# Expert gates as two products of one-hot rows with a high and a low gate row, started at tile 36, with one low half ahead of the first v product

### What does this kernel compute?

```python
def peer_ffn(h, w_query, sub_keys, expert_u, expert_v):
    b, l, d = h.shape
    t_count = b * l
    t = h.reshape(t_count, d)
    q = (t @ w_query).reshape(t_count, PEER_HEADS, 2, PEER_HALF)
    s = jnp.einsum('thpd,hpkd->thpk', q, sub_keys).astype(F32)
    s1, i1 = lax.top_k(s[:, :, 0], PEER_TOPK)
    s2, i2 = lax.top_k(s[:, :, 1], PEER_TOPK)
    ...
    top_s, pos = lax.top_k(cand_s, PEER_TOPK)
    idx = jnp.take_along_axis(cand_i, pos, axis=-1).reshape(t_count, PEER_HEADS * PEER_TOPK)
    gate = jax.nn.softmax(top_s, axis=-1).reshape(t_count, PEER_HEADS * PEER_TOPK).astype(h.dtype)
    ...
        act = jax.nn.gelu(jnp.einsum('pkd,pd->pk', expert_u[ib], tb), approximate=False) * gb
        return jnp.einsum('pk,pkd->pd', act, expert_v[ib])
```

### What was edited?

- The one-hot operands, until now full float32 in the scratch `R`, become an allocation of type float32r (`one`, three buffers) that shares its place with the scratch. The gate is split into a rounded high part `GH` and a remainder `GL`. Each token has two products in place of one: the one-hot matrix with high gates, and with low gates, added up in PSUM.
- VectorE builds a group with two comparisons and two multiplications over 128x512 each, in place of one such comparison and four fused compare-and-multiply instructions over 128x128.
- The gates start at tile 36 in both stages. They are spread at one and two groups per tile by turns (first stage, formerly three per tile), and at three groups in four tiles (second stage, formerly one per tile). By the formulas of the diff the last group moves from tile 100 to 123 in the first stage and from 115 to 123 in the second, and the fetch of the first activations and gates from tile 104 to 126, and from 119 to 126. The exponential of the gates comes at tile 32 in both.
- At the start of `peer_down` VectorE makes the low half of the first v tile alone, weights the first activations, and only then makes the other low halves. ScalarE's wait for the last three stores of activations moves behind its first v tile.

```diff
--- before.py
+++ after.py
@@ -1247,6 +1247,8 @@
             av = [pair(st, f"{name}av{i}", [128, w]) for i in range(2)]
 
             with ExitStack() as s1:
+                one = [alloc(s1, f"{name}one{i}", [128, 3, 4, 128], F32R) for i in range(3)]
+            with ExitStack() as s1:
                 R = alloc(s1, f"{name}R", [128, 14848 + 2064 * nt])
             Ag = [alloc(st, f"{name}Ag{i}", [128, 8, w]) for i in range(2)]
             Gg = [alloc(st, f"{name}Gg{i}", [128, w // 32, 8, 32]) for i in range(2)]
@@ -1257,7 +1259,7 @@
             norm_apply(name, h, a, z, spans)
             act.dma(R[:, 8192:10240], d["keys"][l]).then_inc(S("keys_loaded"), name, 16)
             groups = peer_groups(name, A, G, Ag, Gg)
-            peer_up(l, nt, name, h, A, G, R, ga, groups)
+            peer_up(l, nt, name, h, A, G, R, one, ga, groups)
             peer_down(l, nt, name, Ag, Gg, av, halves, groups, then, ada_late(st) if late else None)
 
     def peer_groups(name, A, G, Ag, Gg):
@@ -1272,7 +1274,7 @@
 
         return load
 
-    def peer_up(l, nt, name, h, A, G, R, ga, groups):
+    def peer_up(l, nt, name, h, A, G, R, one, ga, groups):
         s_keys, s_q, s_score, s_top = S("keys_loaded"), S("query_copied"), S("score_sum"), S("routed")
         s_pick, s_exp, s_turn = S("picked"), S("gate_exp"), S("route_turned")
         s_both, s_mm, s_put = S("gate_columns"), S("gates_product"), S("gates_put")
@@ -1288,13 +1290,13 @@
             return R[:, at_:at_ + n]
 
 
+
         first = scr(8192)
         Sc = first[:, 0:2048 * nt].rearrange("p (t n k) -> p t n k", t=nt, n=16)
         eqs = [first[:, 2048 * i:2048 * i + 2048].rearrange("p (h k a) -> p h k a", h=8, k=16) for i in range(4)]
-        one = [first[:, 1024 * i:1024 * i + 1024].rearrange("p (a t i) -> p a t i", a=2, t=4) for i in range(3)]
         second = scr(6656)
-        stage = [first[:, 4096:8192].rearrange("p (i t) -> p i t", t=32),
-                 second[:, 0:4096].rearrange("p (i t) -> p i t", t=32)]
+        row = [first[:, 4608 + 512 * i:5120 + 512 * i].rearrange("p (t i) -> p t i", t=4) for i in range(2)]
+        stage = [R[:, 5632 + 4096 * i:9728 + 4096 * i].rearrange("p (i t) -> p i t", t=32) for i in range(2)]
         keys = second[:, 0:2048]
         qs = [second[:, 2048 + w * i:2048 + w * i + w] for i in range(3)]
         Sr = second[:, 3584:4608].rearrange("p (t n k) -> p t n k", t=4, n=2)
@@ -1309,6 +1311,8 @@
         ap = [scr(128 * nt).rearrange("p (t h k) -> p t h k", t=nt, h=8) for _ in range(2)]
         sel = [scr(128 * nt).rearrange("p (t h k) -> p t h k", t=nt, h=8) for _ in range(2)]
         I1, I2, GA = scr(w), scr(w), scr(w)
+        GH, GL = (x.rearrange("p t h k -> p (t h k)") for x in ap)
+        GH = GH.bitcast(F32R)
         ssum = scr(8 * nt).rearrange("p (t h) -> p t h", t=nt)
         top = scr(8 * nt)
         ixu = ix.bitcast(U32)
@@ -1322,8 +1326,9 @@
         i_ps = bank[3][:, 0:128]
 
 
-        turn_at = 56 if nt == 4 else 50
-        many = {i: (3 if nt == 4 else 1) for i in range(turn_at + 2, 128)}
+        turn_at = 36
+        spread = (1, 2) if nt == 4 else (1, 1, 0, 1)
+        many = {i: spread[i % len(spread)] for i in range(turn_at + 2, 128)}
         behind, n_groups = {}, w // 4
         for i in range(turn_at + 2, 128):
             done = sum(len(x) for x in behind.values())
@@ -1358,7 +1363,9 @@
                 if g >= 3:
                     pe.wait_ge(s_put, (name, g - 3))
                 for t in range(4):
-                    op = pe.mm(bank[g % 3][:, t * 128:(t + 1) * 128], one[g % 3][:, 0, t], one[g % 3][:, 1, t], True, True)
+                    b = bank[g % 3][:, t * 128:(t + 1) * 128]
+                    pe.mm(b, one[g % 3][:, 0, t], one[g % 3][:, 1, t], True, False)
+                    op = pe.mm(b, one[g % 3][:, 0, t], one[g % 3][:, 2, t], False, True)
                 op.then_inc(s_mm, (name, g))
 
             for i in range(128):
@@ -1427,7 +1434,7 @@
                 if i >= 3:
                     act.wait_ge(s_spill[i % 3], (name, i - 3))
                 act.act(ga[i % 3][:, :], bank[4 + i % 4][:, 0:w], ACT.Gelu).then_inc(s_gelu, (name, i))
-                if i == 40 // (5 - nt):
+                if i == 32:
                     act.wait_ge(s_pick, (name, "shifted"))
                     act.act(tvf, tvf, ACT.Exp).then_inc(s_exp, name)
                 for g in behind.get(i - 1, ()):
@@ -1442,8 +1449,6 @@
                     groups(0)
                     groups(1)
             spill(127)
-            for j in range(125, 128):
-                act.wait_ge(s_spill[j % 3], (name, j))
 
         w8 = (slice(0, 8), slice(8, 16))
 
@@ -1534,17 +1539,25 @@
                 dve.wait_ge(s_turn, (name, i))
                 dve.cp(dst, bank[i][:, 0:w]).then_inc(s_pick, (name, "turned", i))
             four = (128, 4, 128)
+            dve.wait_ge(s_pick, (name, "turned", 2))
+            dve.cp(GH, GA).then_inc(s_pick, (name, "gate high"))
+            dve.wait_ge(s_pick, (name, "gate high"))
+            dve.tt(GL, GA, GH.bitcast(F32), SUB).then_inc(s_pick, (name, "gate low"))
             dve.wait_ge(s_iota, name)
-            dve.wait_ge(s_pick, (name, "turned", 2))
+            dve.wait_ge(s_pick, (name, "gate low"))
+
+            def columns_of(x, g):
+                return bc(x[:, 4 * g:4 * g + 4].unsqueeze(2), four)
+
             for g in range(w // 4):
                 o = one[g % 3]
+                dve.tt(row[g % 2], bc(i_ps.unsqueeze(1), four), columns_of(I1, g), ALU.is_equal).then_inc(s_pick, (name, "row", g))
                 if g >= 3:
                     dve.wait_ge(s_mm, (name, g - 3))
-                dve.tt(o[:, 0], bc(i_ps.unsqueeze(1), four), bc(I2[:, 4 * g:4 * g + 4].unsqueeze(2), four), ALU.is_equal)
-                for t in range(4):
-                    n = 4 * g + t
-                    op = dve.ts(o[:, 1, t], iota, I1[:, n:n + 1], GA[:, n:n + 1], ALU.is_equal, MUL)
-                op.then_inc(s_both, (name, g))
+                dve.tt(o[:, 0], bc(i_ps.unsqueeze(1), four), columns_of(I2, g), ALU.is_equal)
+                dve.wait_ge(s_pick, (name, "row", g))
+                dve.tt(o[:, 1], row[g % 2], columns_of(GH.bitcast(F32), g), MUL)
+                dve.tt(o[:, 2], row[g % 2], columns_of(GL, g), MUL).then_inc(s_both, (name, g))
 
         def low():
 
@@ -1560,6 +1573,7 @@
 
     def peer_down(l, nt, name, Ag, Gg, av, halves, groups, then, late):
         s_act, s_res = S("expert_act"), S("expert_added")
+        s_spill = [S(f"act_spilled{i}") for i in range(3)]
         after, b_sum = then
         s_ag = [S("act_loaded0"), S("act_loaded1")]
         s_gg = [S("gates_loaded0"), S("gates_loaded1")]
@@ -1590,6 +1604,9 @@
                 if late:
                     late[0](i)
                 k = i // 8
+                if i == 1:
+                    for j in range(125, 128):
+                        act.wait_ge(s_spill[j % 3], (name, j))
                 if i % 8 == 1 and 1 <= k < 15:
                     act.wait_ge(s_act, (name, "gated", 8 * k - 1))
                     groups(k + 1)
@@ -1614,8 +1631,9 @@
                 dve.wait_ge(s_act, (name, "hi", i))
                 dve.tt(p[1][:, :], x, p[0][:, :].bitcast(F32), SUB).then_inc(s_act, (name, i))
 
+            lo_to(v[0], v[0])
+            weigh(0)
             lo_to(v[0])
-            weigh(0)
             for i in range(128):
                 if i < 127:
                     weigh(i + 1)
```

### Where does the old version spend its time?

How to read it: one execution, slowest core, us unless ns; L and a number is a source line. 1 busy time by engine, 2 the same in 40 slices (tenths; PEclk the granted TensorE clock), 3 DMA queues, 4 the chain that set the end, 5 groups by cost and what they waited for, 6 DMA issues and landing times.

```text
span 4259.6 us, 58496 instructions
## 1 busy us (share of the span) xinstructions
PE 3909.2 (92%) x23644; PEld 3440.6 (81%) x23644; DVE 2502.5 (59%) x5025; ACT 1554.9 (37%) x2353; POOL 867.3 (20%) x404
## 2 busy tenths in 40 slices
PE   7997888899999998999999988899998999776799
PEld 4667777778888887788888876789998999755699
DVE  4554544479507883067766665592943777543475
ACT  2323333333235553221111134444663333432353
POOL 0003333034543333300000000287662000000000
PEclk8998888899999999999999998899999999875799
DMA  5330000123444556467776621257777877321255
GB/s 176 99 122 22 1 1 1 30 84 128 149 147 163 195 196 244 158 201 240 239 245 231 243 85 35 85 181 218 247 243 239 278 266 263 125 71 46 84 159 158
DMA packets 225595, 649.37 MB, mean 152 GB/s; under 512 B 20144, under 2 KB 89648, under 8 KB 217520
## 3 DMA queue, kind: packets, MB, share of 16 engines
q1 hardware_dynamic: 120448, 406.11, 30.3%
q10 hardware_dynamic: 104880, 239.53, 15.6%
HBM read 543.33 MB, written 101.71 MB: 151 GB/s over the span
## 4 chain that ended last, share of the span: by engine, by line
PE 85%; DVE 8%; ACT 4%; POOL 1%; ACTq 1%; DMA 1%; issue 1%; DVEq 0%; POOLq 0%
PE ps L130 84%; DVE g_b L77 2%; PE ps L133 2%; POOL lo L77 1%; ACTq L72 1%; ACT s_s L122 1%; ACT g_b L121 1%; DVE s_s L83 1%; DVE s_st L95 0%; DVE g_b L89 0%; DVE n_rs L98 0%; DVE lo L77 0%; ACT L121 0%; DMA pcA<-pcga 0%; DVE hn_r L98 0%
## 5 line engine op out<-in xcount | busy, mean ns | idle before, releaser
L125 ACT ACTIVATE hi<-ring 128x1024 fp32r<-128x1024 f32 x725 | 767.3, 1059 | 1040.5 <-PE ps L130 930.7
L77 POOL TENSOR_TENSOR lo<-ring,hi 128x1024 fp32r<-128x1024 f32 x288 | 723.2, 2514 | 1770.9 <-ACT hi L125 1770.8
L77 DVE TENSOR_TENSOR lo<-ring,hi 128x1024 fp32r<-128x1024 f32 x437 | 533.1, 1222 | 443.8 <-ACT hi L125 442.9
L130 PE MATMUL ps<-pahh,hi 128*128 128x512 f32 x1152 | 455.4, 395 | 18.8 <-POOL lo L77 11.8
L130 PE MATMUL ps<-pahl,hi 128*128 128x512 f32 x1152 | 450.2, 391 | 0.0
L130 PE MATMUL ps<-pahh,lo 128*128 128x512 f32 x1152 | 449.9, 391 | 0.0
L130 PE MATMUL ps<-pchh,hi 128*128 128x256 f32 x1152 | 337.0, 292 | 25.9 <-POOL lo L77 20.0
L130 PE MATMUL ps<-pchh,lo 128*128 128x256 f32 x1152 | 328.9, 286 | 0.0
L130 PE MATMUL ps<-pchl,hi 128*128 128x256 f32 x1152 | 328.9, 285 | 0.0
L130 PEld LDWEIGHTS ps<-pahh,hi 128*128 128x128 f32 x1152 | 217.6, 189 | 63.7 <-POOL lo L77 12.8
L77 POOL TENSOR_TENSOR g_b<-g_b,g_c 128x512 f32<-128x512 f32 x112 | 143.9, 1304 | 601.8 <-DVE g_b L89 496.4
(11 more groups left out here) (433 smaller groups left out, 9173.0 us busy)
## 6 DMA issues: line engine op xcount, KB each, us to landing
ring<-in_u SPq DMA_DIRECT2D x256, 512.0 KB, 3.7
ring<-in_v SPq DMA_DIRECT2D x256, 512.0 KB, 3.7
paA<-paga ACTq DMA_DIRECT2D x128, 256.0 KB, 2.4
paG<-paR ACTq DMA_DIRECT2D x16, 2048.0 KB, 8.6
paAg<-paA ACTq DMA_DIRECT2D x16, 2048.0 KB, 8.4
paGg<-paG ACTq DMA_DIRECT2D x16, 2048.0 KB, 16.6
late_w<-in_adat ACTq DMA_DIRECT2D x56, 512.0 KB, 3.9
ring<-in_ffn_up SPq DMA_DIRECT2D x44, 512.0 KB, 3.8
```

The lines of the kernel that those rows point to most:

```text
L77: return Op(self.e.tensor_tensor(out, a, b, op) if self.real else None)
L125: return Op(self.e.activation(out, a, ACT.Copy, scale=scale) if self.real else None)
L130: return Op(self.e.matmul(out, l, r, start=start, stop=stop, skip_group_check=skip) if self.real else None)
```

### What were the times without the change?

| | before |
|---|---|
| time, median of 3 runs | 4268.09 us (4260.17 to 4273.49) |
| profiled execution: its time | 4260.88 us |
| profiled execution: its span | 4259.6 us |
| mean granted TensorE clock | 0.941 of full speed |
| TensorE matmul busy (PE) | 3909.2 us, 92% of the span |
| VectorE busy (DVE) | 2502.5 us, 59% |
| ScalarE busy (ACT) | 1554.9 us, 37% |
| GpSimd busy (POOL) | 867.3 us, 20% |
| share of the chain that ended last: TensorE, VectorE, ScalarE | 85%, 8%, 4% |

### What did the forecast say?

The prediction took TensorE to bound the two expert stages. From 4268 us it added 7 for the gate products and took off 5 for the fetch, giving 4270 us, range 4192 to 4292.

### Faster or slower?

New time over old: 0.9978, so close to no change.

| | before | after |
|---|---|---|
| time, median of 20 runs | 4264.75 us | 4254.75 us |
| ratio, with its 95% interval | | 0.9978 (0.997 to 0.9985) |
| profiled execution: its span | 4259.6 us | 4250.2 us |
| mean granted TensorE clock | 0.941 | 0.942 |

A forecast was written before the change was run, and what follows sets the result against it.

The forecast's parts named there:

- The price of a gate product: Expert stages, TensorE: each of eight split-operand products per group, 128 columns wide, costs 0.112 us, a floor set by weight exchange.
- The sum of the products: Gate products of all 192 groups in both expert stages: 172 us against about 165 before, 7 us more.
- VectorE stays hidden: VectorE's four new passes at about 0.7 us, 4.2 us per tile of at least 5.4 us, stay hidden.
- The fetch, the step that failed: Fetch at tile 126: its blockage coincides with the wait for the first v product, 5 us back over both stages.
- Start and spread of the gates: Gates in the expert stages: the start from tile 36 stays hidden, with no time given to it.
- The strongest way to the other side: Gate products: one-pass weights load in half the time, 0.066 us each, 64 us less, 4200 us; faster by over 0.3%: 0.37.

### Why the prediction named the right places and the wrong sign

The main cause of the measured 10 us is that the fetch of the first activations and gates, which keeps ScalarE idle for some 20 us (22.0 before, 20.3 after), now falls into the wait for the first v product, and that this product's start no longer stands behind the blocked queue. With only the late fetch, the low half made first and the moved wait for the stores put into the kernel before, and with its gate products and their tiles untouched, the kernel took 4254.1 us, ratio 0.9966 (0.9954 to 0.9978); the whole change took 4254.75, ratio 0.9978.

The forecast was 4270 us, 2 us slower than before, in a range of 4192 to 4292. The measured 4254.75 us lies in the range, which was wide for the price of a product, but the change goes the other way. Point by point:

- **The price of a gate product.** The prediction took 0.112 us for a one-pass product of 128 columns, not the 0.066 us of its columns, since records with the same weights and 8 or 16 columns cost that. It is 0.109 us. With 64 columns in place of 128 it was 0.106 us, and in the kernel before records with 64 weight columns cost 0.069 us even at half the clock, so the exchange of the weights sets it. The Trainium skill, "TensorE: Matmul & The Clock Gate", section "LDWEIGHTS (loading the stationary operand)", gives a load the time of its columns divided by 1.2, in ns, an estimate of 107 ns for 128 columns; the 0.106 to 0.109 us of the runs agree.
- **The sum of the products.** Seven us more was forecast, from 172 us against about 165. By its own price of 0.217 us the old products are 166.4 us, so the forecast should have read 5.6. With the old products put back and all else changed, the u part of the first stage was 4.0 us shorter and the kernel took 4249.09 us, ratio 0.996 (0.9945 to 0.9975). The sign holds by the trace. By the times it is only likely, since that interval overlaps the one of the whole change.
- **VectorE stays hidden.** In the first stage it did, with TensorE at 100.00 of 100 us between 1400 and 1500 us. But its passes were taken for 0.7 us, and the multiplications from scratch to scratch averaged 1.05 us in the first stage and 1.70 in the second. In the second stage nothing was left to spare (changed kernel, from:to, us, busy of PE, PEld, DVE, ACT and POOL, clock, DMA share, GB/s):

```profile
2909.00:3027.00 118.00, 118.00 (x999) 118.00 (x998) 117.83 (x105) 69.56 (x92) 84.22 (x34) 1.00 0.70 226
```

  VectorE was busy for 117.83 of 118 us. TensorE never waited for its operands there, and lost 0.9 us once, waiting for GpSimd. That the work stayed hidden there is in part luck: a multiplication took 2.4 times the 0.7 us that it was given.
- **The fetch, the step that failed.** "I give that 5 us back over both stages." That was a share of the 24.3 us that TensorE was read to lose around the fetches. The mechanism was named, the blockage coinciding with the wait for the first v product, but the 5 us were not worked out from anything. In the kernel before with only the fetch and the start of v changed, the two expert stages together were 11.8 us shorter (2526.7 to 2514.9 us). The first stage shows how. Its u part is 13.3 us shorter (931.1 to 917.8): the wait behind the fetch, 11.0 us in the trace of before, leaves as a whole, and with it a stretch of 10.2 us at a granted clock of 0.50 in which TensorE had restarted. Against that the gap between the last u product and the first v product grows only until the gates have landed, to 12.2 us from 7.5. With -12 in place of -5 and 4 in place of 7, the sum is already 8 us faster, not 2 us slower.
- **Start and spread of the gates.** The start at tile 36 was said to stay hidden and was given nothing, and the spread and the exponential were given no term at all. With the old products, these three shortened the u part of the second stage by 6.6 us (501.9 to 495.3) and left the first as it was (917.8 to 918.4). About 2 us of that lie at tiles 8 to 32, where TensorE waits for GpSimd's low halves; there the exponential with its two table loads on ScalarE, 1.28 us each, had come at tile 13. About 4 us lie in tiles 120 to 124, where TensorE had stood behind a late u tile. The three kernels with the late fetch and the old tiles all lost 2.3 to 4.5 us there, and the four with the new spread nothing. Both parts were read from the traces and not tried by themselves.
- **The strongest way to the other side.** It was that weights of one-pass products load in half the time, at 0.066 us a product, giving 4200 us. They do not: a product costs 0.109 us.

The three parts, each from one trace, add up: -11.8 us for the fetch and the start of v, -4.7 for the gates' start and spread, +5.2 for the new products (2510.2 to 2515.4). Of the 5.2 the 4.0 in the first stage's u part are sure: they are 0.031 us in each of its 128 groups. The rest is as large as the scatter between traces; 1.3 us of it is a longer gap in the first stage, which was not there when the new products had half their columns. Together that is -11.3 us of the two stages; the rest of the profiled execution was 2 us longer, and the times differ by 10.

What could have undone it was the start of the v product. With the late fetch alone the kernel took 4277.32 us, ratio 1.0025 (1.0016 to 1.0035). With the whole change, but again three low halves ahead of the first weighting and the wait for the last stores at the end of the u part, it took 4281.3 us, 1.0028 (1.0017 to 1.0039). With the late fetch and the one low half, but ScalarE still waiting for the last stores at the end of the u part, it took 4267.04 us, 1.0001 (0.9992 to 1.0009).

### What carries over to other kernels?

A transfer that blocks its queue costs what the engines behind that queue are then late with; put it where they are idle anyway, and count the two waits as the longer one, not their sum. Before doing so, see which work stands in program order behind the blocked queue: here three low halves and a wait for stores, together, cost 16 us in the first stage and 8 in the second once the queue was blocked (gaps of 28.2 and 20.4 us against 12.2 and 12.2). A stall can also cost more than its length, as TensorE restarted at half clock behind this one. Splitting a product into two cheaper passes pays only if their columns, and not the exchange of the weights, set the price: here two passes of 128 columns cost 0.218 us, and the one full float32 product 0.213.

### What did the runs show of the hardware?

- A matrix product with 128x128 weights of 4 bytes is not cheaper than about 0.106 us at full clock: 0.106 with 64 columns, 0.109 with 128, 0.120 with 256 (500 products in 59.95 us of the kernel before).
- The issue of a 256 KB store took 14.30 us (before), 11.98 us (after) and 12.46 us (late fetch alone) behind 8 MB of fetches on the same queue, where it otherwise takes 0.33 us, and the engine's next work waited for it. The third of the four fetches had itself taken 7.74 us (before) and 8.41 us (after).
- TensorE's granted clock fell from 1.00 to 0.50, the lower of its two levels (1.2 and 2.4 GHz), for 10.2 us from 1683.7 us of the kernel before, in and after a wait of 9.1 us. Without that wait (late fetch with the new start of v) it stayed at 1.00 from 1660 to 1700 us.
- VectorE's passes with two inputs from SBUF wait for GpSimd, and those with one of them in PSUM do not. The instructions that write the one-hot operands of the first stage (min/median/max in ns, first and last start):

```profile
L77 DVE TENSOR_TENSOR paone<-paR x256: 677/684/2906, 1183.5 to 1758.7; 128x512 fp32r<-128x512 f32 x128
L77 DVE TENSOR_TENSOR paone<-ps,paR x128: 676/692/693, 1182.9 to 1757.5; 128x512 fp32r<-128x512 f32 x128
```

  The one goes up to 2.9 us, a little longer than a GpSimd pass (2.6 us on average). In the changed kernel every one of these passes that overlaps no GpSimd pass took under 0.69 us, in both stages, and all those of over 0.9 us overlap one. GpSimd's own passes grew from 2.51 to 2.62 us. The Trainium skill, "GPSIMD Engine Reference", section "1. Specifications", says that GpSimd's SBUF interfaces are shared with VectorE and contended by VectorE instructions with two SBUF inputs; the trace agrees, with 0.68 us alone and up to 2.91 us beside GpSimd.
